# Rows of an activation tile moved from a stride of 2048 bytes to 2112

## The edit

The tile act_t gets rows of 2112 bytes, of which the first 2048 are used, so that feature tile k begins 64 k bytes further on within a block of 512 bytes; within a row the high and low parts lie together as before. The small tiles behind it are shifted, and two of them (coef, ssmall) go to the end of the memory; x_tok, g_t, o_t and all that lie from BIG on keep their addresses. Every instruction stays as it is but for its addresses.

```diff
-        act_t = at("act_t", 81920 + 64, [P, KT, 2, T], F32R)
-        SMALL = 81920 + 64 + 32768
+        act_t = at("act_t", 81920 + 64, [P, KT, 2 * T + 16], F32R)[:, :, 0:2 * T].rearrange("p k (h t) -> p k h t", h=2)
+        SMALL = 81920 + 64 + 33728
         const = at("const", SMALL, [P, CONST_COLS])
         par = at("par", SMALL + 640, [P, PAR_COLS])
         sinks = at("sinks", SMALL + 2304, [P, NH])
-        coef = at("coef", SMALL + 2432, [P, 9, RT])
-        smax = at("smax", SMALL + 3168, [P, 4, 3])
-        ssmall = at("ssmall", SMALL + 3232, [P, 5, 8])
-        stats = at("stats", SMALL + 3392, [P, TOK, 4, 6])
-        lnv = at("lnv", SMALL + 3584, [P, TOK, 6])
+        stats = at("stats", SMALL + 2432, [P, TOK, 4, 6])
+        lnv = at("lnv", SMALL + 2624, [P, TOK, 6])
+        smax = at("smax", SMALL + 2688, [P, 4, 3])
         ident = const[:, CONST_ID:CONST_ID + P]
         dist = raw_tail[:, 3, 0:3 * P]
-        BIG = SMALL + 3648 + 64
+        BIG = SMALL + 2752
+        coef = at("coef", BIG + 93184, [P, 9, RT])
+        ssmall = at("ssmall", BIG + 94208, [P, 5, 8])
```

## The computation

```python
def reference(x, w_in, ...):
    for l in range(DEPTH):                       # DEPTH = 1
        proj = x @ w_in[l]                       # 2048 -> 11776
        q, k, v, rx, ry, gl = jnp.split(proj, SPLIT_POINTS, axis=-1)
        y_attn = sliding_window_attention(q, k, v, attn_sinks[l]) @ w_attn_proj[l]
        rx = causal_dwconv(rx, rnn_conv_w[l], rnn_conv_b[l])
        hr = rg_lru(rx, lru_wa[l], lru_ba[l], lru_wi[l], lru_bi[l], lru_lambda[l])
        y_rnn = (hr * jax.nn.gelu(ry, approximate=True)) @ w_rnn_proj[l]   # 2560 -> 2048
        g_attn, g_rnn = jnp.split(jax.nn.sigmoid(gl + b_gate[l]), 2, axis=-1)
        mix = (g_attn * y_attn + g_rnn * y_rnn) @ w_out[l]
        x = layer_norm(ALPHA * x + mix, ln1_g[l], ln1_b[l])
        up = x @ ffn_w_up[l]                     # 2048 -> 6144
        gate = causal_dwconv(x @ ffn_w_gate[l], ffn_conv_w[l], ffn_conv_b[l])
        f = (jax.nn.gelu(gate, approximate=True) * up) @ ffn_w_down[l]
        x = layer_norm(ALPHA * x + f, ln2_g[l], ln2_b[l])
    return x
```

## The kernel as it stood

| what | value |
|---|---|
| median of 3 runs | 1750.17 us (1748.99 to 1750.59) |
| the profiled execution's own time | 1746.61 us |
| its span | 1744.8 us |
| granted TensorE clock, mean | 0.997 |
| PE busy | 1713.1 us (98%), 13020 matmuls |
| DVE busy | 1026.4 us (59%) |
| ACT busy | 843.8 us (48%) |
| DMA, mean | 182 GB/s |

### One profiled run, no edit

One profiled execution on the slowest core, in us unless ns is written; L12 is line 12 of the kernel. 1 busy time (PEld: TensorE's weight loads), 2 busy tenths in 40 slices (PEclk: granted clock), 3 DMA queues, 4 the chain that ended last, 5 costly groups with the idle time before them and its releaser, 6 DMA issues.

```text
span 1744.8 us, 32111 instructions
## 1 busy us (share of the span) xinstructions
PE 1713.1 (98%) x13020; PEld 1632.1 (94%) x13020; DVE 1026.4 (59%) x1190; ACT 843.8 (48%) x1027; POOL 31.4 (2%) x30
## 2 busy tenths in 40 slices
PE   7999999999999999999999999999999999999996
PEld 7999999999999999999888999998889999999885
DVE  6696695444446666556557666655444556565556
ACT  5567566444346666644436444444333444444332
POOL 0000000000000000000000000000000000000002
PEclk9999999999999999999999999999999999999998
DMA  9364463565544344455754565565556555555551
GB/s 315 128 223 156 141 205 126 191 216 186 194 142 159 124 166 139 150 194 192 285 173 152 186 192 192 186 226 190 193 192 193 185 178 191 192 178 184 192 193 72
DMA packets 157142, 317.15 MB, mean 182 GB/s; under 512 B 6008, under 2 KB 11800, under 8 KB 156312
## 3 DMA queue, kind: packets, MB, share of 16 engines
q1 hardware_dynamic: 157080, 316.28, 54.5%
HBM read 314.16 MB, written 2.10 MB: 181 GB/s over the span
## 4 chain that ended last, share of the span: by engine, by line
PE 94%; DVE 2%; ACT 2%; issue 1%; DMA 0%; DVEq 0%; SPq 0%; ACTq 0%
PE bank L268 69%; PE bank L295 20%; PE bank L484 2%; PE bank L554 1%; PE bank L541 1%; PE bank L280 1%; ACT s_buf L787 1%; ACT w_hi L239 1%; PE bank L532 0%; ACT ln_t L845 0%; DVE s_buf L1028 0%; DMA x_tok<-in_x_dram 0%; DVE res L1239 0%; DVE res L1235 0%; DVE smax L1032 0%
## 5 line engine op out<-in xcount | busy, mean ns | idle before, releaser
L268 PE MATMUL bank<-act_t,w_hi 128*128 128x256 f32 x5952 | 1058.0, 280 | 8.2 <-DVE w_lo L246 8.2
L246 DVE TENSOR_TENSOR w_lo<-raw,w_hi 128x1024 fp32r<-128x1024 f32 (+1 forms) x552 | 694.7, 1271 | 610.4 <-ACT w_hi L239 610.2
L239 ACT ACTIVATE w_hi<-raw 128x1024 fp32r<-128x1024 f32 (+1 forms) x552 | 599.9, 1095 | 752.3 <-PE bank L268 547.2
L268 PEld LDWEIGHTS bank<-act_t,w_hi 128*128 128x128 f32 x5952 | 908.4, 188 | 12.6 <-issue 5.9
L268 PE MATMUL bank<-act_t,w_lo 128*128 128x256 f32 x2976 | 831.3, 279 | 0.0
L268 PEld LDWEIGHTS bank<-act_t,w_lo 128*128 128x128 f32 x2976 | 558.4, 188 | 0.0
L295 PE MATMUL bank<-w_hi,f_t 128*128 128x512 f32 x768 | 238.6, 392 | 0.0
L295 PEld LDWEIGHTS bank<-w_hi,f_t 128*128 128x128 f32 x768 | 144.2, 188 | 32.0
L295 PE MATMUL bank<-w_lo,f_t 128*128 128x512 f32 x384 | 150.2, 391 | 0.0
L268 PE MATMUL bank<-g_t,w_hi 128*128 128x256 f32 x640 | 113.1, 281 | 0.0
L268 PEld LDWEIGHTS bank<-g_t,w_hi 128*128 128x128 f32 x640 | 98.2, 190 | 0.0
(11 more groups left out here) (137 smaller groups left out, 940.4 us busy)
## 6 DMA issues: line engine op xcount, KB each, us to landing
raw<-in_w_in_dram SPq DMA_DIRECT2D x52, 1024.0 KB, 5.0
raw<-in_ffn_w_gate_dram SPq DMA_DIRECT2D x48, 1024.0 KB, 5.1
raw<-in_ffn_w_up_dram SPq DMA_DIRECT2D x48, 1024.0 KB, 5.1
raw<-in_ffn_w_down_dram SPq DMA_DIRECT2D x48, 1024.0 KB, 5.1
raw<-in_w_in_dram SPq DMA_DIRECT2D x32, 1280.0 KB, 5.9
raw<-in_w_rnn_proj_dram SPq DMA_DIRECT2D x16, 1280.0 KB, 6.1
raw<-in_w_attn_proj_dram SPq DMA_DIRECT2D x16, 1024.0 KB, 5.1
raw<-in_w_out_dram SPq DMA_DIRECT2D x16, 1024.0 KB, 5.2
```

The source lines that it names most:

```text
L239: nc.scalar.activation(w_hi[:, slot, 0:size], raw[:, chunk, half:half + size], ACT.Copy)\
L246: nc.vector.tensor_tensor(w_lo[:, slot, 0:size], raw[:, chunk, half:half + size], w_hi[:, slot, 0:size].bitcast(F32), ALU.subtract).then_i ...
L268: last = nc.tensor.matmul(dst, w[:, slot, at_ % size:at_ % size + P], moving[:, kt, part, :], start=(kt == 0 and n == 0 and c % 2 == 0), s ...
```

## Forecast, written ahead of the run

TensorE, busy for 98% of the span, was taken to bound the kernel. The 9,312 matmuls with act_t times about 0 ns left the forecast at 1749 us, range 1722 to 1755 us.

## On the chip

The edit hardly moved the run time (-0.34%).

The changed kernel took 1742.08 us (median of 9 runs, 1740.73 to 1744.11), the kernel before 1748.99 us beside it (median of 9, 1743.3 to 1751.07): a ratio of 0.9966, 95% interval 0.9953 to 0.9979. So it is faster by about a third of a per cent. The forecast had called no change the likeliest; its range held the time. Three later runs lie far above all others and are left out of every comparison here: two of ten of the changed kernel (2413.59 us at a granted clock of 0.654, 8577.79 us at 1.000) and one of thirteen of the kernel before beside them (1871.28 us at 0.848).

What follows compares the result with a forecast made beforehand.

Steps and rivals of the forecast that it cites:

- likeliest case: Whole kernel: no change, 1749 us, within 0.2%; chance 0.49.
- only the interval between matmuls can change: Matmuls with act_t on lines 268 and 295: no instruction added or removed, writes few and hidden, so only start-to-start intervals count.
- Two tiles at one address differ in pace: g_t and o_t, same offset, stride and weight slots, take 281 and 276 ns; so row phase doesn't seem to set the interval.
- 9,312 matmuls times about 0: Matmuls with act_t, 8,928 on line 268 and 384 on line 295: about 0 ns each.
- On the fast side: act_t rows in turn avoid the weights' phase: up to 4.5 ns per matmul, half gives 1730 us; chance 0.34.
- On the slow side: A jump of phase at each new act_t row costs 1 to 2 ns per matmul, about 1760 us; chance 0.17.

## Afterwards

### Why the prediction was right in its range and wrong in its likeliest case

The main cause of the gain, as the traces show it: the stage with g_t, whose tile and instructions the change leaves alone, runs at 113.3 ns from one matmul to the next instead of 117.8. These are two steady paces of TensorE, the fast and the slow rhythm, both at a granted clock of 1.00. The stage took 112.95 us in both traces of the kernel before and 108.71 in both of the changed one. That is 4.24 of the 5.76 us between the two first traces. The matmuls with act_t itself gave some 2 us, and the first 120 matmuls took 1.45 back, at a granted clock of 0.75 from 15 to 20 us against 1.00. Which part of the change made g_t fast isn't isolated: with the small tiles behind act_t moved and its rows as before, g_t took 108.71 us too, but the stage with o_t fell into the slow rhythm, 90.4 us instead of 87.0, and the kernel took 1749.45 us.

- *TensorE sets the time, and only the interval between matmuls can change.* Right: 98% busy before and after, and the chain of waits lies on it for 94 and 95%.
- *Two tiles at one address differ in pace, so the address of a row isn't what sets it.* Half right. A row's phase (where its first byte lies within a block of 512 bytes) doesn't fix the pace: with all rows of act_t 128 bytes later, in one phase, the same rows ran at 281 ns in the recurrence and at 276 in the feed-forward stages. But the two tiles were read as two fixed paces. They were two paces that one stream can have: in the feed-forward stage of the kernel before, act_t itself ran at 0.34 us for three matmuls and, behind a pause of 0.84 us, at 0.353.
- *So nothing changes: 9,312 matmuls times about 0.* This is the step that failed. From "the address doesn't fix the pace" it went to "the address has no effect". The addresses do bear on the time: with the small tiles moved and rows of 2048 bytes the kernel took 1749.45 us, and 1721.89 with these rows 128 bytes later. The stages that fell into the other rhythm were also such where no address changed, as g_t and o_t. But the addresses don't settle it alone, as a second trace of the kernel before had a stretch of 144 matmuls slow that was fast in the first. The sum counted only matmuls that touch act_t, and the largest term of the measured difference, the 4.24 us of g_t, was left out. That the range held the time is in part luck: it was drawn for act_t's own intervals, which gave some 2 us.
- *On the fast side up to 4.5 ns for each of 8,928 matmuls, 40 us, of which half.* The 4.5 ns were right: they are the difference of the two rhythms. But rows of 2112 bytes, which begin at eight phases in turn, don't reach the fast rhythm. Their intervals of 112 to 122 ns have a mean of 117.5, so that each matmul wins 0.3 ns. What came nearest to the 40 us, at 24, is a single phase: rows of 2048 bytes in the phase of g_t and o_t gave 1721.89 us, a ratio of 0.9884 (0.9839 to 0.9929).
- *On the slow side some 10 us, for a jump of phase at each row.* It did not happen here, but it is close by: with all these rows 64 bytes earlier the kernel took 1756.44 us, 1.0061 times the kernel before, from dearer intervals of act_t (272.4 and 273.5 us for the feed-forward stages) and from o_t and the last f_t stage, which fell into the slow rhythm.

That the moved small tiles by themselves brought the kernel's gain is ruled out: with them moved and the rows as before its ratio was 1.002 (0.9994 to 1.0045). That they have no part in it is not, as g_t was fast there. The changed kernel repeats: in a second trace each of its long stages took the same time within 0.01 us. What stays open is what in the chip keeps the two rhythms, and what settles the one a stage begins in: in every trace g_t was fast when the last weight load ahead of it began 114 to 116 ns before its matmul, and slow at 107 and 110, but that distance was never set by itself, four short matmuls ahead of the stage left it slow, and o_t was fast in five traces and slow in three at 107 to 108. Only single executions were traced, so which stages were fast in the other timed runs isn't known.

The Trainium skill, "TensorE: Matmul & The Clock Gate", section "Back-to-back issue gap", says that in a stream of weight loads and matmuls both set the spacing, and gives 262 cycles for an isolated matmul of 256 columns, by estimate 109 ns at 2.4 GHz. By that rule the matmul alone doesn't explain the spacing here; the trace agrees so far that both rhythms, 113.3 and 117.8 ns, are above that figure. "Perfetto Trace Analysis", section "Tensor Engine Instruction (MATMUL, LD_WEIGHTS)", of the Trainium skill says that the end of a matmul in the profile is computed. No run here shows how; the duration of the same g_t matmuls fell from 281 to 276 ns as the interval between their starts fell by 4.5, and the account above goes by starts.

### What to carry to other kernels

In a kernel bound by a stream of weight loads and matmuls, look at the intervals between starts stage by stage before you look at tiles: one stage at two paces, or two traces of one kernel with a stage at two paces, means that 4% of that stage can come and go without any change to it. Then a change of layout has to be judged by all stages behind it and in several traces, and the base address is a cheap thing to try: three placements of one tile whose first bytes lie within 192 of each other (one with rows of 2048 bytes, two with rows of 2112) gave 1721.89, 1742.08 and 1756.44 us here. Don't take the rule "turn the phases" from this case: of two kernels that do, one is faster and one slower than the kernel before, which doesn't.

### What was not expected of the hardware

- A steady stream of 128x128 loads and matmuls of 256 columns has two stable rhythms at a granted clock of 1.00 and without any wait, 340 and 353 ns for three. A stage holds one for up to 2,304 matmuls.
- The rhythm can change at a pause of less than a microsecond: ahead of one of 0.84 us in a feed-forward stage of the kernel before it was fast, and behind it the 2,160 matmuls took 4.5 ns more each, 9.7 us. That the pause is the reason isn't shown: with the rows of act_t 128 bytes later a pause of 0.82 us in the same place left it fast, and in a second trace of the kernel before the stage was slow throughout without a pause.
- Line 295, with 512 columns, shows the same for f_t: 131.6 us for its 576 matmuls in all other traced stages that were compared, 134.2 in the last one of the kernel with the new rows begun 64 bytes earlier.
- With the rows in changing phases the time was steadier: 1740.7 to 1744.1 us in the 17 runs compared, where the kernel before went from 1738.4 to 1751.6.
